# Thirteen weight products of the last block by Strassen's scheme instead of six

### Which function is being tuned?

```python
h = _rmsnorm(x, g_mix[l])
rq, rk, rv, rg, nq, nk, nv, xq, gate_logits = jnp.split(h @ w_in[l], split_points, axis=-1)
y_ret = _retention_branch(rq, rk, rv, rg, ret_decay_fwd[l], ret_decay_bwd[l], ret_norm_gain[l], w_ret_o[l])
y_na = _neighbourhood_attention(nq, nk, nv, na_rpb[l]) @ w_na_o[l]
y_xa = _memory_cross_attention(xq, _rmsnorm(mem, g_mem[l]), w_mem_kv[l]) @ w_xa_o[l]
g_ret, g_na, g_xa = jnp.split(jax.nn.sigmoid(gate_logits), N_BRANCHES, axis=-1)
x = x + (g_ret * y_ret + g_na * y_na + g_xa * y_xa) @ w_out[l]
x = x + _hierarchical_moe(...)
```

### What does the change do?

- Seven more chunks go by the seven products: the two gate chunks of the cross attention, the values of the neighbourhood attention, its two gate chunks, and rq and rk. They are thirteen now.
- The seven products are split into functions (`first` to `seventh`), and attention steps, or products of the next or previous chunk, stand between dependent ones.
- The weight sum that had a work buffer of its own overwrites its block in the ring slot, behind the first product, and the three sums of a chunk come in another order.
- rq and rk are collected in SBUF and rotated from there, where the rotation read PSUM before. The sigmoid of the two attention gates runs over 128 x 1024 elements once all quarters are added.
- The small operations for the decay rows (`lg`) come sooner, before the values chunk.
- VectorE's work on the retention output is split up between the sums of the last two chunks.
- At the kernel's start TensorE makes seven products of the identity that nobody reads, instead of four.

```diff
+RAW_HEADS = dict(q=8192, k=9216)
...
-        weight_sum = [[W(at, 4, 256) for at in (RET["sd"], RET["tmp"], RET["sd"], RET["tmp"], W_AB, RET["tmp"])], prm[:, 0, 1, :].rearrange("p (c n) -> p c n", c=4)]
+        weight_sum = prm[:, 0, 1, :].rearrange("p (c n) -> p c n", c=4)
...
+        GATE_X, VALUES_N, GATE_N, HEADS, VALUES_R, GATE_R, GATE = 0, 2, 3, 5, 7, 9, 11
+        seven_to = [quarters(W(XA["gate"], TC, D), c0) for c0 in (0, 512)] + [quarters(W(NA["v"], TC, 512))]
+        seven_to += [quarters(W(NA["gate"], TC, D), c0) for c0 in (0, 512)] + [quarters(W(RAW_HEADS[name], TC, 512)) for name in "qk"]
+        for at in (RET["v"], RET["rg"], RET["gate"]):
+            seven_to += [quarters(W(at, TC, D), c0) for c0 in (0, 512)]
...
+            def first(n):
+
+                m = len(sevens)
+                sevens.append(n)
                 chunk(n)
-                b = bank("a", by=(S("last_part"), m + 1))
-                opened.append(b)
-                full("a", partial(b, 0, tokens_of(0, 0), block_of(n, 0, 0), True))
-
-            def seven(m, n, between):
-
-
-                chain = opened[m]
-                full("v", partial(bank("v", by=(S("corner"), 3 * m + 1)), 0, tokens_of(0, 1), block_of(n, 1, 0), True))
+                chains.append(bank("a", by=(S("last_part"), m + 1)))
+                opened.append(taken["a"])
+                full("a", partial(chains[m], 0, tokens_of(0, 0), block_of(n, 0, 0), True))
+                return m
+
+            def second(m):
+
+                full("v", partial(bank("v", by=(S("corner"), 3 * m + 1)), 0, tokens_of(0, 1), block_of(sevens[m], 1, 0), True))
+
+            def sixth(m):
+
+                pe.wait_ge(S("token_sums"), 4)
                 pe.wait_ge(S("kept"), 3 * m + 1)
+                pe.wait_ge(S("weight_sums"), 4 * m + 2)
+                partial(chains[m], 0, token_sums[:, 1], weight_sum).then_inc(S("part"), 1)
+
+            def seventh(m):
+
+                corners.append(bank("a", by=(S("corner"), 3 * m + 3)))
+                cornered.append(taken["a"])
                 pe.wait_ge(S("weight_sums"), 4 * m + 3)
-                partial(chain, 0, token_sums[:, 1], weight_sum[1]).then_inc(S("part"), 1)
-                corner = bank("a", by=(S("corner"), 3 * m + 3))
-                cornered.append(taken["a"])
-                full("a", partial(corner, 0, token_sums[:, 2], block_of(n, 0, 1), True))
+                full("a", partial(corners[m], 0, token_sums[:, 2], block_of(sevens[m], 0, 1), True))
+
+            def fifth(m):
+
                 pe.wait_ge(S("kept"), 3 * m + 2)
-                partial(chain, 0, token_sums[:, 0], weight_sum[0][m]).then_inc(S("part"), 1)
-                between()
+                partial(chains[m], 0, token_sums[:, 0], block_of(sevens[m], 0, 0)).then_inc(S("part"), 1)
+
+            def third(m):
+
                 pe.wait_ge(S("kept"), 3 * m + 3)
-                partial(chain, 0, token_sums[:, 3], block_of(n, 1, 1)).then_inc(S("part"), 1)
+                partial(chains[m], 0, token_sums[:, 3], block_of(sevens[m], 1, 1)).then_inc(S("part"), 1)
+
+            def fourth(m):
+
                 pe.wait_ge(S("corner"), 3 * m + 2)
                 pe.wait_ge(S("weight_sums"), 4 * m + 4)
-                partial(corner, 0, tokens_of(1, 1), block_of(n, 1, 0)).then_inc(S("part"), 1)
+                partial(corners[m], 0, tokens_of(1, 1), block_of(sevens[m], 1, 0)).then_inc(S("part"), 1)
                 return S("part"), 4 * m + 4
+
+            def sixth_to_fifth(m):
+
+                sixth(m)
+                seventh(m)
+                fifth(m)
+
+            def seven_made(m):
+
+                pe.wait_ge(S("corner"), 3 * m + 3)
+                pe.wait_ge(S("last_part"), m + 1)
...
-            for _ in range(4):
+            for _ in range(7):
...
-            freed[n] = turned(as_cols(n), xT, DC, 4, "a", "xa"); n += 1
+            w = as_cols(n)
+            two_turned(w, xT, DC, 0, "a", "xa")
+            tokens_there.append((S("xT_v"), made["xT_v"]))
+            gate_0 = first(n + 1)
...
             scores(att_x, 0, xa_q, xa_k)
-            w = as_cols(n)
-            tile(w, xT, DC, 512, 0, "a", "gate")
+            second(gate_0)
+            sixth_to_fifth(gate_0)
             scores(att_x, 1, xa_q, xa_k)
             turn_weights(att_x, 0)
-            freed[n] = tile(w, xT, DC, 512, 1, "a", "gate"); n += 1
+            third(gate_0)
+            freed[n] = fourth(gate_0); n += 1
+            gate_1 = first(n)
             scores(att_x, 2, xa_q, xa_k)
             turn_weights(att_x, 1)
-            w = as_cols(n)
-            tile(w, xT, DC, 512, 0, "a", "gate")
+            second(gate_1)
+            sixth_to_fifth(gate_1)
             scores(att_x, 3, xa_q, xa_k)
+            turn_weights(att_x, 2)
+            third(gate_1)
             values(att_x, 0, xa_v)
-            turn_weights(att_x, 2)
-            freed[n] = tile(w, xT, DC, 512, 1, "a", "gate"); n += 1
-            turn_weights(att_x, 3)
+            freed[n] = fourth(gate_1); n += 1
...
+            values_n = first(n)
             scores(att_n, 2, na_q, na_k)
             turn_weights(att_n, 1)
-            w = as_cols(n)
-            tile(w, xT, DC, 512, 0, "a", "na")
+            second(values_n)
+            sixth_to_fifth(values_n)
             scores(att_n, 3, na_q, na_k)
             turn_weights(att_n, 2)
-            freed[n] = tile(w, xT, DC, 512, 1, "a", "na"); n += 1
+            third(values_n)
+            freed[n] = fourth(values_n); n += 1
+            gate_0 = first(n)
             scores(att_n, 4, na_q, na_k)
             turn_weights(att_n, 3)
-            wait_made("na")
+            second(gate_0)
+            seven_made(values_n)
             values(att_n, 0, na_v)
-            w = as_cols(n)
-            tile(w, xT, DC, 512, 0, "a", "gate")
+            sixth_to_fifth(gate_0)
             scores(att_n, 5, na_q, na_k)
             turn_weights(att_n, 4)
-            freed[n] = tile(w, xT, DC, 512, 1, "a", "gate"); n += 1
+            third(gate_0)
+            freed[n] = fourth(gate_0); n += 1
...
+            sixth_to_fifth(k)
+            wait_made("joined")
+            values_0 = first(n + 1)
+            third(k)
+            freed[n] = fourth(k); n += 1
+            second(values_0)
+            sixth_to_fifth(values_0)
+            values_1 = first(n + 1)
+            third(values_0)
+            freed[n] = fourth(values_0); n += 1
...
+            def skip_corner():
+
                 took[0] += 1
...
+            def gated(gate, m):
+
+                act.wait_ge(S("corner"), 3 * m + 3)
+                for t in range(TC):
+                    act.activation(gate[:, t, :], gate[:, t, :], ACT.Sigmoid).then_inc(S("gate_a"), 1)
...
+            act.wait_ge(S("joined_v"), 4)
+            keep_first_part(GATE_N)
+            turn_weights(att_n, 3)
             weights(att_n, 4)
-            turn_weights(att_n, 3)
-            gate = W(NA["gate"], TC, D)
-            act.wait_ge(S("joined_v"), 4)
-            empty(gate[:, 0, 0:512], "gate", ACT.Sigmoid)
+            skip_corner()
+            keep_part(GATE_N, 1)
+            keep_part(GATE_N, 2)
+            turn_weights(att_n, 4)
             weights(att_n, 5)
-            turn_weights(att_n, 4)
-            empty(gate[:, 1, 0:512], "gate", ACT.Sigmoid)
+            last_part(GATE_N)
...
             def sum_weights(m):
 
                 n = sevens[m]
-                t_1, t_2 = weight_sum[0][m], weight_sum[1]
-                dve.wait_ge(S(f"slot{n % RING}"), landed[n])
-                dve.tensor_tensor(t_1, block_of(n, 0, 1), block_of(n, 0, 0), ALU.subtract).then_inc(S("weight_sums"), 1)
-                dve.tensor_tensor(block_of(n, 0, 1), block_of(n, 1, 1), block_of(n, 0, 1), ALU.subtract).then_inc(S("weight_sums"), 1)
+                dve.wait_ge(S("a_full"), opened[m])
+                dve.tensor_tensor(block_of(n, 0, 0), block_of(n, 0, 1), block_of(n, 0, 0), ALU.subtract).then_inc(S("weight_sums"), 1)
                 if m > 0:
                     dve.wait_ge(S("part"), 4 * (m - 1) + 1)
                 dve.wait_ge(S("weight_sums"), 4 * m + 1)
-                dve.tensor_tensor(t_2, block_of(n, 1, 1), t_1, ALU.subtract).then_inc(S("weight_sums"), 1)
+                dve.tensor_tensor(weight_sum, block_of(n, 1, 1), block_of(n, 0, 0), ALU.subtract).then_inc(S("weight_sums"), 1)
+                dve.tensor_tensor(block_of(n, 0, 1), block_of(n, 1, 1), block_of(n, 0, 1), ALU.subtract).then_inc(S("weight_sums"), 1)
...
+            sum_weights(VALUES_N)
+            peaks(att_n, 2, bias=near)
+            first_corner(VALUES_N)
+            normal(att_n, 2)
+            other_corner(VALUES_N, 3)
+            peaks(att_n, 3, bias=near)
+            normal(att_n, 3)
+            other_corner(VALUES_N, 2)
+            sum_weights(GATE_N)
+            peaks(att_n, 4, bias=near)
+            first_corner(GATE_N)
+            output(oT[:, 0, :], True)
```

(216 more changed lines are left out.)

231 lines of the change are left out of this document (103 added, 128 removed).

### Where does the old version spend its time?

How to read it: one execution, slowest core, us unless ns; L and a number is a source line. 1 busy time by engine, 2 the same in 40 slices (tenths; PEclk the granted TensorE clock), 3 DMA queues, 4 the chain that set the end, 5 groups by cost and what they waited for, 6 DMA issues and landing times.

```text
span 1744.8 us, 19211 instructions
## 1 busy us (share of the span) xinstructions
PE 1680.0 (96%) x8350; PEld 880.0 (50%) x8350; DVE 365.2 (21%) x823; ACT 289.8 (17%) x558; POOL 60.8 (3%) x91
## 2 busy tenths in 40 slices
PE   8999999989899999999999998999999999999997
PEld 7665434433333685634433333346654785565653
DVE  0341000000000324300000000032132762422222
ACT  1401101100010122111101010114141120222212
POOL 3000000000000100000000000023000000000000
PEclk9999999999999999999999999999999999999999
DMA  9778999999999945899999999999153435599996
GB/s 337 274 278 346 429 426 427 429 428 426 426 428 425 389 159 197 331 427 428 427 427 428 427 427 426 428 390 288 59 207 120 169 121 202 232 365 425 424 424 267
DMA packets 84852, 597.35 MB, mean 342 GB/s; under 512 B 5816, under 2 KB 14768, under 8 KB 51472
## 3 DMA queue, kind: packets, MB, share of 16 engines
q1 hardware_dynamic: 81168, 586.28, 82.7%
q0 software_dynamic: 3584, 9.65, 1.7%
HBM read 594.87 MB, written 1.05 MB: 342 GB/s over the span
## 4 chain that ended last, share of the span: by engine, by line
PE 65%; issue 18%; DMA 15%; DVE 1%; ACT 0%; POOL 0%; POOLq 0%; SPq 0%; DVEq 0%
PE psum L792 29%; DMA ring<-in_w_gate_dram 13%; PE psum L534 12%; PE psum L577 8%; PE psum L592 3%; PE psum L777 3%; PE psum L827 2%; PE psum L584 2%; DMA ring<-in_w_up_dram 2%; PE psum L640 1%; PE psum L526 1%; PE psum L737 1%; PE psum L653 1%; PE psum L668 1%; PE psum L848 1%
## 5 line engine op out<-in xcount | busy, mean ns | idle before, releaser
L792 PE MATMUL psum<-ring,xT 128*64 128x512 f32 (+1 forms) x2048 | 424.7, 562 | 35.7 <-DMA ring<-in_w_gate_dram 15.0
L792 PEld LDWEIGHTS psum<-ring,xT 128*64 128x64 f32 x2048 | 145.9, 137 | 285.2 <-issue 250.8
L792 PE MATMUL psum<-ring,work 128*64 128x512 f32 x1056 | 234.4, 593 | 2.0 <-ACT work L1491 1.4
L534 PE MATMUL psum<-ring,xT 128*128 128x512 f32 x400 | 176.0, 593 | 0.0
L2069 DVE TENSOR_TENSOR work<-work,psum 128x512 f32<-128x512 f32 (+1 forms) x48 | 43.4, 904 | 630.7 <-PE psum L792 624.8
L792 PEld LDWEIGHTS psum<-ring,work 128*64 128x64 f32 x1056 | 75.2, 137 | 146.1 <-issue 139.3
L534 PEld LDWEIGHTS psum<-ring,xT 128*128 128x128 f32 x400 | 74.7, 190 | 88.6 <-issue 88.5
L577 PE MATMUL psum<-xT,ring 128*128 128x256 f32 x512 | 113.3, 380 | 0.7 <-DVE xT L1752 0.7
L1491 ACT COPY work<-psum 128x512 f32<-128x512 f32 (+1 forms) x48 | 24.7, 515 | 523.3 <-PE psum L848 523.3
L577 PEld LDWEIGHTS psum<-xT,ring 128*128 128x128 f32 x512 | 96.2, 190 | 14.5 <-DVE xT L1752 1.3
L792 PE MATMUL psum<-work,xT 128*64 128x512 f32 (+1 forms) x416 | 76.6, 513 | 0.0
(11 more groups left out here) (309 smaller groups left out, 1467.7 us busy)
## 6 DMA issues: line engine op xcount, KB each, us to landing
ring<-in_w_up_dram SPq DMA_DIRECT2D x53, 2048.0 KB, 24.0
ring<-in_w_down_dram SPq DMA_DIRECT2D x52, 2048.0 KB, 23.5
ring<-in_w_gate_dram SPq DMA_DIRECT2D x51, 2048.0 KB, 22.6
ring<-in_w_in_dram SPq DMA_DIRECT2D x16, 2048.0 KB, 11.2
ring<-in_w_exp_up_dram SPq DMA_DIRECT2D x16, 2048.0 KB, 18.8
ring<-in_w_exp_down_dram SPq DMA_DIRECT2D x10, 2048.0 KB, 20.6
work<-in_w_gate_dram SPq DMA_DIRECT2D x9, 2048.0 KB, 15.3
work<-in_w_exp_gate_dram SPq DMA_DIRECT2D x9, 2048.0 KB, 15.6
```

Source lines behind the costliest of these rows:

```text
L534: ins = pe.matmul(b[:, cols_at[0]:cols_at[1]], lhsT=lhsT(c), rhs=rhs(c), start=(c == order[0]), stop=(c == order[-1]))
L792: ins = pe.matmul(to[part * CAP:(part + 1) * CAP, 0:n], lhsT=lhsT, rhs=w[:, half * n:(half + 1) * n], start=first, stop=last)
```

### How fast was the old version?

| what | value |
|---|---|
| median of three runs | 1745.51 us (1744.64 to 1747.76) |
| the profiled execution, its own time | 1746.5 us |
| its span in the profile | 1744.8 us |
| TensorE busy | 1680.0 us (96%) |
| VectorE / ScalarE busy | 365.2 us (21%) / 289.8 us (17%) |
| DMA | 597.35 MB, mean 342 GB/s |
| chain of waits | PE 65%, issue 18%, DMA 15% |

### Faster or slower?

Faster: a run takes 0.75% less time than it did.

The changed kernel takes 1731.22 us (median of 6 runs, 1729.4 to 1734.4), the kernel before 1744.24 us in the runs beside it (median of 6, 1741.59 to 1747.76). The ratio is 0.9925 with a 95% interval of 0.9914 to 0.9935: 13.0 us faster, 11.3 to 15.0 by the interval.

The account below looks back on a forecast made before the run. The prediction took TensorE to bound the kernel where the change acts, busy throughout at full clock. From 1745.5 us it took 12.5 saved and added 2.5 of waits: 1735.5 us, range 1732.5 to 1740.5.

Parts of the forecast that it names:

- the waits of the new chunks: Mixing part: products depend on VectorE and ScalarE in turn, with softmax steps queued there; 0 to 1 us each, 2.5 in all.
- the case that the prediction named as the strongest for a slower kernel: In-order VectorE and ScalarE queues put a softmax step before a needed copy in most of thirteen chunks: 19 us, ending at 1752.
- the saving of a chunk: Mixing part: an ordinary chunk costs 13.7 us, one in seven products 11.9; seven chunks save 7 x 1.8 = 12.5 us.
- the time that the sum began from: The kernel before was taken at 1745.5 us, from which the saving was subtracted and the waits added.
- The three more unread products at the start: Opening: dummy products add six records, 1.6 us, to a 0.86 us gap; sooner clock or weight loads cover it, counted as nothing.
- The decay rows are off the path.: VectorE's decay-row operations, like the split of the retention output, were claimed to be off the path; no time was counted.
- The experts behind: Behind the mixing part: DMA share 1.01 but TensorE busy throughout; slots freed sooner start loads sooner, so both should shift together.

### Why was the prediction wrong?

The prediction was 1735.5 us, range 1732.5 to 1740.5. The measured time, 1731.22 us, lies 1.3 us under the range. The direction was right, and so was the mechanism of the gain, less TensorE time for each chunk; the term for waits was not.

**The main cause.** The change made the kernel 13.0 us faster, and 11.42 of them come from the mixing part of the last block: between the same two norm operations it took 326.84 us before and 315.42 after. These two times came again to the hundredth when only the unread products of the opening were changed, in the kernel before (326.84) and in the changed one (315.42). TensorE is never idle in the chunks of either kernel (its only wait in the stretch, 0.7 us, is the same in both), and a chunk there costs 12.09 us in seven products (56 records of 256 columns at 0.216 us) against 13.74 us as an ordinary one (32 of 512 columns at 0.429 us). Seven chunks at 1.65 us are 11.55 us. With the two gate chunks of the cross attention made ordinary again, the stretch took 3.21 us more, 1.61 each. The Trainium skill (FP8 and Floating Point Precision, TensorE Precision Notes) says that a true float32 product takes four passes of the array. An estimate from that, if one column of a pass goes through in each cycle of 2.4 GHz, is 4 x 256 / 2.4 = 0.427 us for a 256-column product; the trace fits it with two records in 0.432 us.

**The step that failed: the waits of the new chunks.** The prediction took 0 to 1 us of waiting for each, 2.5 us in all, since the products depend on copies and sums in VectorE's and ScalarE's queues. There was none to be seen: 7 x 1.65 is 11.55 and the trace shows 11.42, so what waits and switches added is 0.13 us in all, although VectorE's busy time over 60 us of the attention stretch rose from 15.3 to 39.1. (The prediction had read its room from the emptiest 20 us, with 2.8 busy.) It was the order of steps in the diff that set this term, and it was priced by a guess instead of being followed step by step. With scores and turnings of five chunks moved from between the fifth and third product to behind the fourth, the same work took 20 us more in this stretch and the kernel 1752.0 us, slower than before: five waits for a copy (2.3 us in all), four for a PSUM bank (8.4 us, up to 2.13 each), and behind the longer ones a granted clock of 0.85 to 0.88. So the case that the prediction named as the strongest for a slower kernel, a softmax step in the queues ahead of a needed copy, is a real one; it is what this scheme does when the steps are put elsewhere. That the prediction's figure for it was also 1752 us is chance: it had thirteen waits of 1.5 us and no lower clock.

**A term that was mis-sized: the saving of a chunk.** Predicted were 1.8 us a chunk and 12.5 in all; 1.65 and 11.55 were there. The pitch of the 256-column records, the time from one start to the next, was taken from their count in 20 us (95 of them, 0.211 us) where it is 0.216, 92.6 in 20 us: records that only reach into the window are counted too, and one lasts 0.379 us. The prediction's arithmetic was loose besides: its own pitches give 13.8 and 11.8 us where it wrote 13.7 and 11.9, and 7 x 1.8 is 12.6; half of the 512-column pitch would have given 12.1, nearly the measured 12.09. This error of 1.0 us went against the first one.

**Where the net sum went.** Predicted for the last block: 12.5 - 2.5 = 10.0 us; measured 11.4. Another 1.3 us are in the time that the sum began from: 1745.51 us as the median of three runs, 1744.24 us as the median of six. The rest is 1.6 us (13.0 - 11.4), with an uncertainty of about 2. With its waits at nothing the prediction would have said 1733.0 us, inside its own range. It took the lower starting time and the unexplained rest as well to bring the measured time below it.

**The three more unread products at the start**, counted as nothing. In the changed kernel's profile the opening was 3 us shorter, which looked like the missing term. Alone in the kernel before they gave a ratio of 0.9995 (0.9986 to 1.0005), and the changed kernel without them stood at 0.9935 (0.9922 to 0.9947) against 0.9925 (0.9914 to 0.9935). The ratios point to 1 to 2 us, the medians to 1.0 and 3.1, and neither difference is beyond its interval, so whether they carry part of the remaining 1.6 us stays open. Two executions with four of these products took 9.16 and 7.14 us for the same 32 records that follow. The Trainium skill (TensorE: Matmul & The Clock Gate, Part 1) says that the number of slow products at a kernel's start varies from run to run; the two rows agree.

**"The decay rows are off the path."** Right for the place they were given. Moved back behind the values chunks in the changed kernel, they made the stretch 2.41 us longer with a wait of 2.22 us at a product, and the kernel took 1735.16 us, ratio 0.9949 (0.9934 to 0.9963). With the added weight sums VectorE has no such room left where it was 16.7 us of 20 busy already, so moving them was part of what made the gain possible.

**The experts behind.** The prediction said that they would shift as a whole, and they did: from the first expert product to the last norm operation it took 215.0 us in the kernel before, 214.8 in the changed one and 215.3 in the changed kernel with four unread products. What differs is the routing between the mixing part and the experts: 26.8, 25.2 and 28.9 us in these executions. The granted clock falls there in all of them, among small products, and where and for how long it is low differs (two stretches of 5 us at 0.58 and 0.50 in the longest, 0.87 and 0.79 in the shortest). The two with the change lie on either side of the one without, so the 1.6 us that the changed kernel's profile gains there are no effect that these runs can give to the change.

### What carries over to other kernels?

Where TensorE is the bound and never idle, a scheme that trades products for sums pays its record count exactly (here 1.65 us a chunk), but only as long as TensorE has independent work until each copy, sum or freed bank that a product depends on is there. Follow the queues of the other two engines one step at a time, PSUM banks and all: the same work in another order cost 20 us, more than the whole gain. Take the price of a product from start to start of its records and not from counts in a window, and read a lead at an early mark against several executions before it is given to a change.

### What did the runs show of the hardware?

- A wait of 2.13 us of TensorE, with one of 0.46 us some 5 us ahead of it, was followed by products at a lower clock (granted 0.85 and 0.88 over the two stretches of 10 us shown, 1.00 without the waits), which added 1.7 us to the waits of one chunk. A single wait of 2.22 us, in the changed kernel with the decay rows late, was not: the granted clock read 1.00 from 1370 to 1390 us, and the 16 records behind it took 3.72 us against 3.62.
- In the opening, 16 records of 128 columns took 3.67 us behind four unread products and a gap, and 2.48 us behind seven and no gap, while the same 16 take 1.91 us later on. The profile's granted clock reads 1.00 in all of these windows: half the rate, which is what the level of 1.2 GHz gives, showed in the records' own durations and not in that column.
- The routing of the last block took 25.2 to 28.9 us in the executions above although its instructions are the same: its stretch of lower clock fell at another place in each and was longest in the longest.
